# Head norm of a bidirectional GLA layer: the sum of squares as two fp32r products instead of one fp32 product, with the last chunks' squares in another order

**Trace summary.** How to read it: one execution, slowest core, us unless ns; L and a number is a source line. 1 busy time by engine, 2 the same in 40 slices (tenths; PEclk the granted TensorE clock), 3 DMA queues, 4 the chain that set the end, 5 groups by cost and what they waited for, 6 DMA issues and landing times.

```text
span 2200.4 us, 34708 instructions
## 1 busy us (share of the span) xinstructions
PE 2171.5 (99%) x13888; PEld 1968.9 (89%) x13888; DVE 1616.0 (73%) x1677; ACT 983.0 (45%) x1119; POOL 274.1 (12%) x173
## 2 busy tenths in 40 slices
PE   8999999999999999999999999999999999999998
PEld 7999989999999999999989999887788888888888
DVE  6788534576877977979687886354769779778897
ACT  5886333352433343333358864232523433433435
POOL 2111225122000000000311222151220000000010
PEclk9999999999999999999999999999999999999999
DMA  4011003246654554554351111032466544643644
GB/s 150 23 51 49 30 20 97 85 169 216 229 192 147 210 184 169 185 208 167 108 148 32 51 40 38 20 105 77 168 229 215 200 181 153 239 173 131 248 153 154
DMA packets 126929, 299.45 MB, mean 136 GB/s; under 512 B 9840, under 2 KB 30576, under 8 KB 126832
## 3 DMA queue, kind: packets, MB, share of 16 engines
q1 hardware_dynamic: 59568, 171.53, 22.5%
q10 hardware_dynamic: 67264, 126.55, 16.9%
HBM read 264.19 MB, written 33.85 MB: 135 GB/s over the span
## 4 chain that ended last, share of the span: by engine, by line
PE 91%; DVE 4%; ACT 2%; DMA 2%; issue 1%; POOL 0%; SPq 0%; DVEq 0%; ACTq 0%; POOLq 0%
PE banks L1223 22%; PE banks L1260 22%; PE banks L843 18%; PE banks L1069 10%; PE banks L1013 5%; PE banks L900 3%; DMA X<-t_mem 1%; PE banks L905 1%; PE banks L1098 1%; PE banks L1360 1%; PE banks L888 1%; PE banks L887 1%; PE banks L1367 1%; PE banks L1337 1%; PE banks L1316 1%
## 5 line engine op out<-in xcount | busy, mean ns | idle before, releaser
L1223 PE MATMUL banks<-X,w_hl 128*128 128x260 f32 (+1 forms) x2268 | 363.5, 319 | 0.1
L1223 PEld LDWEIGHTS banks<-X,w_hl 128*128 128x128 f32 x2268 | 323.7, 188 | 34.4 <-DMA X<-t_mem 0.6
L1260 PE MATMUL banks<-sum_hi,w_hl 128*128 128x260 f32 (+1 forms) x1440 | 310.3, 320 | 0.0
L843 PE MATMUL banks<-X,w_hl 128*128 128x348 f32 (+2 forms) x1680 | 301.9, 335 | 0.0
L843 PEld LDWEIGHTS banks<-X,w_hl 128*128 128x128 f32 x1680 | 271.7, 188 | 14.1 <-issue 1.3
L1069 PE MATMUL banks<-X,w_hl 128*128 128x348 f32 (+2 forms) x1584 | 261.3, 325 | 4.1 <-ACT li L1695 4.1
L1069 PEld LDWEIGHTS banks<-X,w_hl 128*128 128x128 f32 x1584 | 253.4, 190 | 10.4 <-ACT li L1695 4.6
L1260 PEld LDWEIGHTS banks<-sum_hi,w_hl 128*128 128x128 f32 x1440 | 223.5, 188 | 21.2
L1260 PE MATMUL banks<-sum_lo,w_hl 128*128 128x260 f32 (+1 forms) x720 | 191.0, 319 | 0.0
L735 POOL TENSOR_SCALAR w_hl<-w_raw 128x1024 fp32r<-128x1024 f32 x37 | 44.2, 1193 | 990.7 <-PE banks L1223 516.9
L1917 ACT ACTIVATE sum_hi<-hid 128x1040 fp32r<-128x1040 f32 (+1 forms) x72 | 76.8, 1067 | 200.7 <-PE banks L1260 200.7
(11 more groups left out here) (284 smaller groups left out, 3928.0 us busy)
## 6 DMA issues: line engine op xcount, KB each, us to landing
w_raw<-w_units SPq DMA_DIRECT2D x142, 512.0 KB, 3.5
r<-w_units SPq DMA_DIRECT2D x88, 512.0 KB, 4.0
X<-t_mem ACTq DMA_DIRECT2D x52, 520.0 KB, 5.5
X<-t_mem ACTq DMA_DIRECT2D x52, 512.0 KB, 5.5
X<-t_mem SPq DMA_DIRECT2D x32, 520.0 KB, 5.4
X<-t_mem SPq DMA_DIRECT2D x32, 512.0 KB, 5.3
t_extra<-t_mem ACTq DMA_DIRECT2D x19, 520.0 KB, 4.4
t_extra<-t_mem ACTq DMA_DIRECT2D x19, 512.0 KB, 4.9
```

The lines of the kernel that those rows point to most:

```text
L843: ins = nc.tensor.matmul(out[:, b, lead:t.width(b)], wp, xp[:, b * t.bn + lead:b * t.bn + t.width(b)], start=first and n == 0, stop=last a ...
L1223: ins = nc.tensor.matmul(banks[:, first + b, 0:t.block], wp, xp[:, b * t.block:(b + 1) * t.block], start=opens and (half, kk, i) == (0, 0, ...
L1260: ins = nc.tensor.matmul(out[:, m + b, :], wp, xp[:, k, b * t.block:(b + 1) * t.block], start=k == 0 and i == 0, stop=k == 1 and i == 2)
```

**Timings so far.**

| what | value |
| --- | --- |
| time, median of 3 (lowest to highest) | 2199.75 us (2198.96 to 2199.83) |
| profiled execution: time, span | 2202.17 us, 2200.4 us |
| granted TensorE clock, mean of the span | 0.997 |
| TensorE matmul (PE) busy | 2171.5 us, 99% |
| TensorE weight load (PEld) busy | 1968.9 us, 89% |
| VectorE (DVE) busy | 1616.0 us, 73% |
| ScalarE (ACT) busy | 983.0 us, 45% |
| GpSimd (POOL) busy | 274.1 us, 12% |
| chain that ended last, share of PE | 91% |

**Reference program.**

```python
def gla_group(q, k, v, g_out, zg_f, zg_b, wg_f, bg_f, wg_b, bg_b, head_norm):
    ...
    o = gla_bidirectional(q, k.astype(jnp.float32), v.astype(jnp.float32), g_f, g_b)
    o = o.reshape(B, T, GLA_HEADS, GLA_DV)
    o = o * lax.rsqrt(jnp.mean(o * o, axis=-1, keepdims=True) + EPS)
    o = o.reshape(B, T, GLA_WIDTH).astype(in_dtype) * head_norm
    return o * jax.nn.silu(g_out)

def hybrid_mixer(...):
    ...
    return jnp.concatenate([y_lru, y_gla], axis=-1) @ w_out
```

**Change tried.** The fp32 product of the ones with a chunk's squares becomes two fp32r products that add into the same bank. ScalarE copies the squares to fp32r (`osq_h`), VectorE subtracts that from the squares (`osq_l`), and TensorE multiplies both by the ones. The shares of the projections stay where they are. In the last chunks the order changes: the squares of chunk 7 are taken between the scores and the outputs of chunk 8, and those of chunk 8 behind the outputs of chunk 9; ScalarE's `head_norm` and VectorE's `out_normed` of chunk 8 move behind chunk 9's squares.

```diff
--- before.py
+++ after.py
@@ -341,6 +341,8 @@
         st = at("st", [128, NC - 1, 4, DV], A_T)
         key_vals = at("key_vals", [128, 4, DV], A_T, extra=4 * (NC - 1) * 4 * DV)
         keys_t = at("keys_t", [128, 2, 4, 128], A_ACC)
+        osq_h = at("osq_h", [128, 4, C], A_ACC, f32r)
+        osq_l = at("osq_l", [128, 4, C], A_T, f32r, extra=4 * (NC - 1) * 4 * DV)
 
         h_old_full = at("h_old", [128, 3, 2, BN], A_D)
         h_old_last = [at(f"h_old{i}", [128, 2, LAST.bn], a) for i, a in enumerate((A_D, A_D + 1, A_SG))]
@@ -517,6 +519,7 @@
         vtok_ready, keys_ready, st_sum, st_ready = sem("vtok_ready"), sem("keys_ready"), sem("st_sum"), sem("st_ready")
         g_s, g_o, g_ss = sem("g_s"), sem("g_o"), sem("g_ss")
         p_fwd, p_ready = sem("p_fwd"), sem("p_ready")
+        osq_high, osq_low = sem("osq_high"), sem("osq_low")
         osq_ready, o_copied, ss_log, ors_ready, oy_ready = (sem(n) for n in ("osq_ready", "o_copied", "ss_log", "ors_ready", "oy_ready"))
         o_gated = sem("o_gated")
         sq_y, acc_done = sem("sq_y"), sem("acc_done")
@@ -1369,11 +1372,13 @@
                     ins.then_inc(g_o, 1)
 
                 def squares(c):
-                    pe.wait_ge(osq_ready, l * NC + c + 1)
+                    pe.wait_ge(osq_high, l * NC + c + 1)
                     if c >= 1:
                         pe.wait_ge(ss_log, l * NC + c)
-                    nc.tensor.matmul(banks[:, 3, 0:HEADS * C], ones[:, :], ki[:, :, chunk(c)], start=True, stop=True)\
-                        .then_inc(g_ss, 1)
+                    out = banks[:, 3, 0:HEADS * C].rearrange("p (i c) -> p i c", c=C)
+                    nc.tensor.matmul(out, ones[:, :].bitcast(f32r), osq_h[:, :, :], start=True, stop=False)
+                    pe.wait_ge(osq_low, l * NC + c + 1)
+                    nc.tensor.matmul(out, ones[:, :].bitcast(f32r), osq_l[:, :, :], start=False, stop=True).then_inc(g_ss, 1)
 
                 def gate_part(h, k):
                     if k == 0:
@@ -1398,7 +1403,11 @@
                 for c in range(NC):
                     if c + 1 < NC:
                         scores(l, c + 1)
+                    if 8 <= c < NC - 1:
+                        squares(c - 1)
                     outputs(c)
+                    if c == NC - 1:
+                        squares(c - 1)
                     if c < len(beside):
                         for h, k in beside[c]:
                             gate_part(h, k)
@@ -1410,7 +1419,8 @@
                         out_part(0, 1)
                     else:
                         out_part(0, 2)
-                    squares(c)
+                    if not 7 <= c < NC - 1:
+                        squares(c)
                 out_part(0, 3)
                 pe.wait_ge(w_ready, l * COUNTED_UNITS + U_OUT + 1 + 3)
                 pe.wait_ge(o_copied, (l + 1) * NC)
@@ -1811,6 +1821,12 @@
                     act.wait_ge(g_o, l * NC + c + 1)
                     nc.scalar.activation(by_rows(ki[:, :, c * C:(c + 1) * C]),
                                          banks[:, 4:6, 0:2 * C].rearrange("p r (j c) -> p r j c", j=2), ACT.Square).then_inc(osq_ready, 1)
+                    act.wait_ge(osq_ready, l * NC + c + 1)
+                    if c == 0:
+                        act.wait_ge(g_kv, (l + 1) * (NC - 1))
+                    else:
+                        act.wait_ge(g_ss, l * NC + c)
+                    nc.scalar.activation(osq_h[:, :, :], ki[:, :, c * C:(c + 1) * C], ACT.Copy).then_inc(osq_high, 1)
 
                 def head_norm(c):
                     act.wait_ge(g_ss, l * NC + c + 1)
@@ -1827,13 +1843,15 @@
                 for c in range(NC):
                     if c == 7:
                         lru_hi(0)
-                    if c >= 1:
+                    if 1 <= c < NC - 1:
                         head_norm(c - 1)
                     if c + 1 < NC:
                         scores_out(c + 1)
                     if c == 8:
                         lru_hi(2)
                     out_square(c)
+                    if c == NC - 1:
+                        head_norm(c - 1)
                     if c == 7:
                         lru_hi(1)
                     if c == 8:
@@ -2561,6 +2579,15 @@
                     V.tensor_copy(by_rows(qi[:, :, c * C:(c + 1) * C]),
                                   banks[:, 4:6, 0:2 * C].rearrange("p r (j c) -> p r j c", j=2)).then_inc(o_copied, 1)
 
+                def square_low(c):
+                    dve.wait_ge(osq_high, l * NC + c + 1)
+                    if c == 0:
+                        dve.wait_ge(st_ready, (l + 1) * (NC - 1))
+                    else:
+                        dve.wait_ge(g_ss, l * NC + c)
+                    V.tensor_tensor(osq_l[:, :, :], ki[:, :, c * C:(c + 1) * C], osq_h[:, :, :].bitcast(f32), ALU.subtract)\
+                        .then_inc(osq_low, 1)
+
                 def out_normed(c):
                     dve.wait_ge(ors_ready, l * NC + c + 1)
                     dve.wait_ge(o_copied, l * NC + c + 1)
@@ -2584,13 +2611,16 @@
                         scaled_out(l, J_SG[h], 0, done(l, J_SG[h]), blk(sg[:, h, :]))
                     if c == 7:
                         lru_lo(0)
-                    if c >= 1:
+                    if 1 <= c < NC - 1:
                         out_normed(c - 1)
                     if c + 1 < NC:
                         select(c + 1)
                     if c == 8:
                         lru_lo(2)
                     out_copy(c)
+                    square_low(c)
+                    if c == NC - 1:
+                        out_normed(c - 1)
                     if c == 7:
                         lru_lo(1)
                     if c == 8:
```

**Forecast.** TensorE was taken to set the time where the change acts. Early chunks save 3.2 us, the tail loses 1.4 us over both layers: 1.8 us faster than 2199.75 us, so 2197.9 us, range 2195.0 to 2200.6 us.

**Effect.** The changed kernel takes 2203.25 us (median of 20 executions, 2199.11 to 2205.42) against 2199.79 us of the kernel before (20 executions, 2198.34 to 2202.66). The medians lie 3.5 us apart. The forecast of 2197.9 us was wrong in its direction, and the time lies above its range (2195.0 to 2200.6 us).

The account below looks back on a forecast made before the run.

Parts of the forecast that it names:

- The saving of the products: Each chunk's squares on TensorE: 0.70 us becomes 0.43 us, saving 0.27 us; counted for chunks 0 to 5, 3.2 us in all.
- The early chunks hide the copy and the low part: Chunks 0 to 6: ScalarE's copy (0.55 us) and VectorE's subtraction (0.6 us) end behind a long enough projection share.
- The wait for the mask: Tail: chunk 7's mask ends only at 330.6, so TensorE waits and what chunks 6 and 7 save is lost.
- The wait for the copy: Tail: chunk 8's output copy slips from 335.4 to about 336.9, so chunk 9's outputs wait until about 336.95, not 336.39.
- The end of the stage: Last chunks: with 0.43 us for each of the two last products, the tail ends about 0.7 us later per layer.
- the strongest way to a slower kernel: Each layer's last VectorE subtraction, stretched about 2.1 us by GpSimd, delays the last product: 2202.1 us; no chance of its own.

**Why the prediction was wrong.**

The main cause of the slower kernel: VectorE's low part of the last chunk's squares (the squares less their fp32r copy) takes 2.7 us instead of 0.59 us in both layers (2.68 and 2.67 us), because GpSimd's subtraction of 2.36 us begins 0.14 us ahead of it, and TensorE idles 1.70 us for it. With GpSimd held back until the low part was made, the kernel measured 0.9998 of the time before, and with the last chunk left in fp32 0.9994, against 1.0013 for the change. It comes on top of the new order of the last chunks, which costs 1.6 us per layer and whose two waits the forecast had. Without the long low part, what the products save and what the new order costs leave a small gain that the measurement can't tell from none.

The sum per layer for the stage from the first product of chunk 0's outputs to the first product of the seventh output tile, by the starts of these instructions in the traces, in the layer in which no clock fell:

| part | us per layer | from |
| --- | --- | --- |
| two fp32r products in chunks 0 to 5 | -1.9 | these chunks alone changed |
| new order of the last chunks | +1.6 | the order alone changed |
| two fp32r products in chunks 6 to 8 | -0.6 | last chunk in fp32: -0.9 in all, less the two rows above |
| two fp32r products in chunk 9, with the long low part | +1.8 | the change, +0.9, against the last chunk in fp32, -0.9 |
| together | +0.9 | the change |

Twice that is 1.8 us, within the measured 1.5 to 4.2 us. In the profiled execution of the change, layer 0 lost about 1.5 us more, to the fall of the granted clock. The third row is what the other rows leave, not a run of its own. With a low part of 0.59 us, chunk 9 would save 0.3 us as the early chunks do, and the table would come to -1.2 us per layer: an estimate from its rows, beside the -0.9 us of the forecast.

- **The saving of the products.** Forecast were 0.27 us per chunk, with the fp32r product scaled from the projections' 0.180 us for 348 columns, 3.2 us for six chunks in two layers. A chunk's squares went from 0.70 to 0.19 + 0.19 us, which saves 0.32 us, and with only the six early chunks changed the kernel was 3.3 us faster (ratio 0.9985, 0.9976 to 0.9994). The mechanism was right, the size a little low.
- **The early chunks hide the copy and the low part.** That held: up to chunk 6 the two fp32r products follow the projection share without a wait.
- **The wait for the mask.** The forecast said that TensorE would wait for the mask of chunk 8's scores, ahead of the scores of chunk 9, once the squares of chunk 7 no longer stood there, since a stretched multiplication holds the mask back. It waits 0.64 us; with the order changed alone and fp32 products it waits 0.33 us, so what chunk 6 saves, 0.32 us, goes into the wait. The forecast counted the saving of chunk 7 as lost too; that doesn't show, as chunks 6 to 8 save 0.6 us together.
- **The wait for the copy.** Forecast was that the outputs of chunk 9 wait for the copy of chunk 8's outputs and so start about 0.56 us later than before (336.95 against 336.39 us). The wait is there, 0.94 us, and with the order changed alone it is 0.94 us as well.
- **The end of the stage: the step that failed.** The forecast gave the low part of chunk 9 about 0.6 us, as in the other chunks, and so a loss of 0.7 us per layer in the last chunks; it took 2.7 us, and TensorE waited 1.70 us for it. The same collision was named, but only as the strongest way to a slower kernel, at 2202.1 us, outside the stated range and without a chance of its own. It is what happened, in both layers. That the time still lies within 0.2% of before, for which the chance was 0.82, says nothing for the mechanism, as the collision as priced is only 0.1% slower. The trace before the change had the sign, in the timeline of layer 0 (the first three lines are of before, the last three of after):

```profile
335.62 1.24 DVE L2556 TENSOR_TENSOR X<-gg,X 128x1040 fp32r<-128x1040 f32 x1 [0.24 <-ACT X L1808]
...
337.08 1.04 POOL L735 TENSOR_SCALAR w_out<-w_raw 128x1024 fp32r<-128x1024 f32 x1 [7.48 <-DVE X L2556]
...
338.21 2.60 POOL L739 TENSOR_TENSOR w_out<-w_raw,w_out 128x1024 fp32r<-128x1024 f32 x1
...
335.27 1.23 DVE L2574 TENSOR_TENSOR X<-gg,X 128x1040 fp32r<-128x1040 f32 x1
...
336.73 1.05 POOL L738 TENSOR_SCALAR w_out<-w_raw 128x1024 fp32r<-128x1024 f32 x1 [8.83 <-DVE X L2574]
...
337.86 2.36 POOL L742 TENSOR_TENSOR w_out<-w_raw,w_out 128x1024 fp32r<-128x1024 f32 x1
```

GpSimd's rounding for the third output tile waits for VectorE's last low part of the LRU group, and its subtraction followed 1.35 us behind the end of that (338.21 against 336.86 us). After the change it follows as closely (337.86 against 336.50 us), and chunk 9's low part, which has other waits, starts at 338.00 us, 1.50 us behind the same end. The Trainium skill, in SBUF — State Buffer, section "SBUF: two separate sides", says that VectorE and GpSimd share a port pair as an exclusive lock for the whole instruction, and that a VectorE operation with two SBUF inputs blocks against a GpSimd operation that reads SBUF, whichever starts first going first. The traces agree: VectorE's subtraction ends 0.46 us after GpSimd's (340.68 against 340.22 us), as if it had run only then; alone it takes 0.59 us.

- **The clock.** The forecast had no term for it. Behind waits of 0.64, 0.94 and 1.70 us the granted clock falls to its lower level (0.62 as the mean of 340 to 344 us). That is layer 0; behind the same waits in layer 1 it stayed at 1.00. With eight products that nothing reads put into the last wait the clock stayed at 1.00 and the stage was 1.5 us shorter in layer 0, but the median was 2203.61 us. So the cost is shown for one trace, and its share of the measured loss isn't settled.

The new order isn't free: alone, with the fp32 products as before, it made the kernel as slow as the whole change (ratio 1.0013, 1.0004 to 1.0022), with waits of 0.33 us for the mask and 0.94 us for the copy. It and the low part of chunk 9 together outweigh the saving; with chunk 9 left in fp32 the order doesn't (0.9994). Whether the long low part would outweigh the saving in the old order isn't shown. Undoing the order in the changed kernel gave 1.0007 (0.9998 to 1.0016) and doesn't isolate it: the squares of chunk 7 then wait 1.43 us for their own low part, VectorE's work meets GpSimd's elsewhere (chunk 8's multiplication took 2.71 us in layer 0, and in layer 1 the low part began 0.16 us ahead of GpSimd), and in layer 0 the granted clock fell to 0.50.

**What to carry to other kernels.**

A new VectorE operation on two SBUF tiles is priced with the GpSimd operation that runs at that time: find what releases the GpSimd work, and if the new operation comes shortly behind the same event, count the meeting as the likely case. Splitting an fp32 product in two fp32r ones pays where independent TensorE work hides the copy and the low part, so leave the last chunks, behind which little such work is left, as they were: the first six of ten chunks alone gave 0.9985. A product that fills a wait is not a cost, so see what its engine will wait for before moving it.

**What the runs showed of the hardware.**

- At a granted clock of 1.00 an fp32r product of 128x128 by 416 columns takes 0.19 us where the fp32 one takes 0.70 us, so two of them cost a little over half of one.
- In these runs the collision between VectorE and GpSimd moved rather than went: with GpSimd held back it met the two multiplications behind (3.87 us for both), and with no low part there it met the same two (3.46 us). A start 0.16 us ahead of GpSimd was enough for VectorE's subtraction to take its 0.59 us; GpSimd's then took 2.68 us instead of 2.36 us.
- TensorE's clock can fall in a stage in which it is busy most of the time: in layer 0 of the changed kernel it was busy 3.36, 3.06 and 3.03 of 4 us in the three stretches before the fall, with waits of at most 1.70 us. The Trainium skill, in TensorE: Matmul & The Clock Gate, section "Part 1: The HAM clock gate", says that the gate sets the clock by how busy TensorE has been recently; the trace of layer 0 agrees, with a mean of 0.62 over 340 to 344 us. In layer 1 waits of 0.68, 0.98 and 1.70 us were followed by no fall, and with the last wait filled or gone none fell in layer 0 either, so these traces don't settle what brings it about.
